# Eight-core DeltaNet and attention trunk: the buffer of diagonal blocks refilled in two halves of rows, fewer and wider transfers around the block solve, and a planned order for SyncE

## The chip, the cores and the metric

The program runs on all 8 cores of one Trainium2 chip. Each core computes the last 128 of the tokens that it is given (core 0 tokens 0 to 127, core 7 tokens 896 to 1023) and works alone; there is no exchange between cores. The metric is the device time of the slowest core in microseconds. The granted clock in the profile is the share of TensorE's full speed that the chip granted in a stretch: 1.00 is 2.4 GHz and 0.50 is 1.2 GHz.

## The reference

Two layers follow one another, each ending in `x <- LayerNorm(alpha * x + mixer(x))`. Layer 0 is a gated DeltaNet with 8 heads of width 128, layer 1 a sliding-window attention. The change touches layer 0 alone. Cut to what matters there:

```
qkv, z, beta, a = split(x @ w_in)
q, k, v = split(silu(causal_conv4(qkv)))          # 8 heads each, width 128
g  = -exp(a_log) * softplus(a + dt_bias);  gc = cumsum(g) in a chunk
decay = exp(gc_i - gc_j) for j <= i
lmat  = strictly_lower((beta k) k^T * decay)
u, w  = triangular_solve(I + lmat, [beta v, beta k exp(gc)])
for each chunk n:                                 # state: 128 x 128
    v_new = u_n - w_n @ state
    o_n   = (q_n exp(gc)) @ state + (q k^T * decay) @ v_new
    state = state * exp(g_last) + k_dec_n^T @ v_new
out = (rmsnorm(o) * norm_g * silu(z)) @ w_out
```

The kernel uses chunks of 128 tokens, 8 of them, which gives the same result as chunks of 64.

## The kernel before

**Work of layer 0.** The projection `x @ w_in` is cut in 24 tiles of 128 columns (k, v and q of 8 heads). `TILE_ORDER` lists them in the order of computing; each k and v tile is two groups of 512 tokens, a q tile one group of 260. Each group is 24 matmuls on TensorE (PE, L775: three passes of float32r parts over 8 slices of rows). ScalarE (ACT) evacuates a group twice (L1139, L1143) and takes a tanh (L1150), VectorE (DVE) does three taps and the product of the convolution (L1356, L1373). Weights come by DMA (`fetch_slice`, L507) and are split in a high part on ACT (L538) and a low part on DVE (L547).

**The chain of one head h.** From the finished keys PE makes turned keys (L828) and key products (L836). The decays come through DRAM into the one buffer `decay`, are masked on GpSimd (POOL, L700, `mask_decay`) and exponentiated on ACT (L1193). DVE forms from them the matrices `nT[h % 2]` (L1450, the step KK), which must wait until the levels of head h-2 are done with that buffer. SyncE (SP) then moves the 32 diagonal 32 x 32 blocks of `nT` to DRAM (L645, "gather", four transfers, one for each group of 32 partitions) and from there into the one buffer `blocks` (L651, "load", four transfers, each of the whole list of blocks to 32 partitions). POOL inverts all blocks at once: it sets `inverse[h % 2]` to an identity (L717, L720), raises `sc_rk` to a power (L724), and runs 31 steps m of a product and a sum (L730, L733), each waiting for the last ("the solve"). At m = 3 it masks the decays of head h+1. Step m reads row m of `blocks`. After the solve it scales `v_tok[h % 2]` (L706, `scale_values`), which needs the values of head h, and the program goes on with head h+1.

**From the solve to the scan.** `scatter_inverse(h)` on SP writes the inverse to DRAM (L630, four transfers of 32 partitions, in runs of 128 bytes), waits for them, and places the blocks in `xT[h % 2]` (L637, four transfers). DVE turns blocks (L1497, the step X), and PE, ACT and DVE combine the blocks in four levels (PE L869, L874, L880, L884; DVE L1504 to L1511). The scan of head h is then 8 chunks of three products in a chain: keys with state (PE L895, DVE L1519), solve (PE L909, ACT L1242), update (PE L923, DVE L1530). `v_tok[h % 2]` is free for head h+2 when the last solve product of head h is done; then DVE turns the values of head h+2 (L1488) and ACT sends them out and in again through DRAM (L519, L524). After the last chunk of head 7 follow the last output products (L947) and the LayerNorm of layer 0.

**What sets the order.** `plan()` (L270) is run when the program is built. It takes the lists of steps made by `steps_of_first_layer`, with a cost for each step, what it waits for, and a rank for each list, and walks them greedily; the orders that come out for PE, ACT and DVE (`PE_PLAN`, `ACT_PLAN`, `DVE_PLAN`) are fixed from then on. POOL's order is written out by hand, and so is SP's: for each h gather(h), load(h), then scatter and placing of h-1. Load(h) waits for the landing of gather(h) and for the end of the solve of h-1, since that solve still reads `blocks`:

```
sp.wait_ge(S["s_pin"], 64 * (h + 1))
if h:
    sp.wait_ge(S["s_inv"], h)
```

After the last head SP waits for the last solve product of head 6 (`wait_solved(sp, GH - 2)`, L657) before it loads what the LayerNorm and layer 1 need (L659 to L661 and further weights).

## Time and profile before

| | us |
|---|---|
| three runs, median | 530.67 |
| three runs, lowest and highest | 529.9, 531.93 |
| the profiled execution | 530.58 |
| its slowest core, core 5, span from first to last instruction | 528.7 |
| its other cores | 514.7 to 525.7 |

All rows are of core 5 in the profiled execution. 1.9 us lie around its span (530.58 - 528.7). The profile gives the busy time of each engine, who waited for whom, each transfer's issue and its time to landing, and a chain of work followed back from the last instruction. A duration in it is that of one execution, and an instruction on POOL is told roughly.

### The profile page before, as it was taken

What the parts mean: (1) busy time and instruction counts of PE and PEld (TensorE: products, weight loads), DVE (VectorE), ACT (ScalarE), POOL (GpSimd) and SP (SyncE); (2) the same over time, 40 slices, a digit from 0 to 9 for tenths busy, and PEclk for the clock granted to TensorE, in tenths of its full rate; (3) what the DMA queues carried; (4) which work ended last, traced back from release to release, by engine and by line L of the source; (5) the groups of instructions that cost most, each with busy time, mean ns of one, the idle gap of its engine ahead of it and who ended that gap; (6) DMA issues with size and microseconds to landing.
All of it is one profiled execution on the core that took longest, in us unless ns stands there. A gap on an engine that the chain in (4) does not pass through costs nothing.

```text
span 528.7 us, 9246 instructions; the slowest of 8 cores (514.7 to 528.7 us)
## 1 busy us (share of the span) xinstructions
PE 456.7 (86%) x3137; PEld 373.1 (71%) x3137; DVE 387.7 (73%) x759; ACT 258.6 (49%) x702; POOL 285.0 (54%) x610
## 2 busy tenths in 40 slices
PE   0899979998977899899999999989489876869983
PEld 0567868876966688778888887768378764657962
DVE  0677797868834786987898989896655548997864
ACT  1576646536614447357456466443423423746740
POOL 2001148878868588588388888788300012395810
PEclk9999989999997999999999999978759968998978
DMA  6724245361251440550641613734717335665411
GB/s 189 222 77 126 83 133 164 120 140 41 51 139 42 130 100 11 171 131 24 168 119 60 161 51 105 190 97 128 210 42 262 98 79 171 218 183 152 133 41 40
DMA packets 51358, 63.48 MB, mean 120 GB/s; under 512 B 30256, under 2 KB 35952, under 8 KB 51312
## 3 DMA queue, kind: packets, MB, share of 16 engines
q10 hardware_dynamic: 14880, 34.15, 21.2%
q1 hardware_dynamic: 36432, 28.75, 20.3%
q8 instruction: 25, 0.41, 0.3%
q14 instruction: 21, 0.17, 0.1%
HBM read 56.03 MB, written 6.85 MB: 119 GB/s over the span
## 4 chain that ended last, share of the span: by engine, by line
PE 46%; DVE 17%; POOL 12%; DMA 11%; ACT 6%; issue 5%; ACTq 1%; SPq 1%; DVEq 0%; POOLq 0%
PE ps L775 16%; POOL rank L730 6%; POOL inverse L733 5%; PE ps L947 4%; DMA v_tok<-in_xt 4%; DMA blocks<-blocks_in 3%; DVE conv L1356 3%; DVE w_lo L547 3%; PE ps L909 3%; PE ps L1097 3%; PE ps L923 2%; PE ps L895 2%; PE ps L790 2%; PE ps L991 2%; DMA w_raw<-in_wa 1%
## 5 line engine op out<-in xcount | busy, mean ns | idle before, releaser
L775 PE MATMUL ps<-act_hi,w_hi 128*128 128x512 f32 (+1 forms) x320 | 123.2, 385 | 7.3 <-DVE w_lo L547 3.7
L775 PE MATMUL ps<-act_hi,w_lo 128*128 128x512 f32 (+1 forms) x320 | 124.3, 388 | 0.0
L775 PE MATMUL ps<-act_lo,w_hi 128*128 128x512 f32 (+1 forms) x320 | 123.9, 387 | 0.0
L730 POOL TENSOR_TENSOR rank<-inverse,blocks 128x60 f32<-128x60 f32 (+24 forms) x248 | 97.3, 392 | 46.2 <-DMA blocks<-blocks_in 27.9
L733 POOL TENSOR_TENSOR inverse<-inverse,rank 128x60 f32<-128x60 f32 (+24 forms) x248 | 93.6, 377 | 19.4
L1356 DVE SCALAR_TENSOR_TENSOR conv<-xs,convw,conv 128x512 f32<-128x512 f32 (+1 forms) x120 | 89.0, 741 | 8.8 <-ACT xs L1143 6.5
L538 ACT ACTIVATE w_hi<-w_raw 128x512 fp32r<-128x512 f32 x132 | 76.3, 623 | 33.4 <-PE ps L775 10.2
L547 DVE TENSOR_TENSOR w_lo<-w_raw,w_hi 128x512 fp32r<-128x512 f32 x102 | 71.5, 728 | 13.4 <-ACT w_hi L538 13.0
L775 PEld LDWEIGHTS ps<-act_hi,w_hi 128*128 128x128 f32 x320 | 61.3, 192 | 16.9 <-DVE w_lo L547 4.7
L775 PEld LDWEIGHTS ps<-act_hi,w_lo 128*128 128x128 f32 x320 | 61.3, 192 | 7.8
L775 PEld LDWEIGHTS ps<-act_lo,w_hi 128*128 128x128 f32 x320 | 61.1, 191 | 8.1
L547 POOL TENSOR_TENSOR w_lo<-w_raw,w_hi 128x512 fp32r<-128x512 f32 x30 | 40.7, 1390 | 31.0 <-ACT w_hi L538 31.0
L1242 ACT ACTIVATE v_new<-ps,sc_cj 128x128 f32<-128x128 f32 x64 | 23.5, 367 | 64.2 <-PE ps L909 63.3
L1150 ACT ACTIVATE th<-conv 128x512 f32<-128x512 f32 (+1 forms) x40 | 23.4, 586 | 26.4 <-DVE conv L1356 25.0
L700 POOL TENSOR_SCALAR_AFFINE_SELECT decay<-decay 128x1024 f32<-128x1024 f32 x8 | 9.4, 1173 | 48.3 <-DMA decay<-gc_rows 47.3
L909 PE MATMUL ps<-resid,xT 128*128 128x128 f32 x112 | 25.7, 314 | 9.2 <-DVE resid L1519 9.0
L1519 DVE SCALAR_TENSOR_TENSOR resid<-ps,sc_nexp,v_tok 128x128 f32<-128x128 f32 x56 | 19.5, 347 | 18.4 <-PE ps L895 18.0
L1139 ACT ACTIVATE conv<-ps,convw 128x512 f32<-128x512 f32 (+1 forms) x40 | 25.5, 636 | 15.4 <-DVE kT L1373 5.7
L1530 DVE SCALAR_TENSOR_TENSOR state<-state,sc_elast,ps 128x128 f32<-128x128 f32 x48 | 16.5, 344 | 22.2 <-PE ps L923 21.7
L923 PE MATMUL ps<-v_new,k_dec 128*128 128x128 f32 x112 | 24.8, 307 | 9.0 <-ACT v_new L1242 9.0
L909 PEld LDWEIGHTS ps<-resid,xT 128*128 128x128 f32 x112 | 20.4, 204 | 16.2 <-DVE resid L1519 13.4
L923 PEld LDWEIGHTS ps<-v_new,k_dec 128*128 128x128 f32 x112 | 20.9, 207 | 13.7 <-ACT v_new L1242 11.0
(232 smaller groups left out, 930.2 us busy)
## 6 DMA issues: line engine op xcount, KB each, us to landing
w_raw<-in_w_tiles ACTq DMA_DIRECT2D x24, 512.0 KB, 3.8
w_raw<-in_wb SPq DMA_DIRECT2D x16, 512.0 KB, 4.6
blocks<-blocks_in SPq DMA_DIRECT2D x32, 128.0 KB, 3.1
v_turn<-v_tok ACTq DMA_DIRECT2D x8, 512.0 KB, 2.7
v_tok<-v_turn ACTq DMA_DIRECT2D x32, 128.0 KB, 3.3
w_raw<-in_wa ACTq DMA_DIRECT2D x8, 512.0 KB, 4.1
w_raw<-in_a_w_out ACTq DMA_DIRECT2D x8, 512.0 KB, 3.9
w_raw<-in_b_w_out SPq DMA_DIRECT2D x8, 512.0 KB, 3.7
```

The costliest lines, as they stand in the source:

```text
L538: act.activation(w_hi[ring_slot(n)][:, cut], w_raw[raw_slot(n)][:, cut], ACT.Copy).then_inc(S["s_whi"], 1)
L547: low = eng.tensor_tensor(w_lo[ring_slot(n)][:, cut], w_raw[raw_slot(n)][:, cut], w_hi[ring_slot(n)][:, cut].bitcast(F32), ALU.subtract)
L730: inner.next(pool.tensor_tensor(part, x[:, 0:rows, m:m + 1].broadcast_to([P, rows, w]), blocks[:, m:m + 1, m + 1:32].broadcast_to([P, rows ...
L733: last = pool.tensor_tensor(x[:, 0:rows, m + 1:32], x[:, 0:rows, m + 1:32], part, ALU.add)
L775: mm = pe.matmul(ps[:, g % 2, 0:WIDTH[g]], lhs[:, k * P:(k + 1) * P], rhs[:, k, cols], start=(i == 0), stop=(i == GROUP - 1))
L909: pe.matmul(scan.y.rearrange("p (a i) -> p a i", a=4), xT[h % 2][:, c, :], rhs, start=True, stop=True).then_inc(S["s_y" + scan.tail], 1)
L923: pe.matmul(scan.su, k_dec[h % KEY_RING][:, c, :], scan.v_new, start=True, stop=True)\
L947: mm = pe.matmul(ps[:, OUT_BANKS[t][half], :], (oT_hi, oT_lo)[part][:, h, t * P:(t + 1) * P], w, start=(h == 0 and i == 0), stop=(h == GH ...
L1139: act.activation(conv[b][:, :], ps[:, g % 2, CONV_K if kind == "q" else 0:WIDTH[g]], ACT.Copy, scale=convw[:, CONV_K - 1, tile:tile + 1])
L1150: act.activation(th[:, 0:conv[b].shape[1]], conv[b][:, :], ACT.Tanh).then_inc(S["s_th"], 1)
L1242: act.activation(scan.v_new, scan.y, ACT.Copy, scale=sc["cj"][:, h, b:b + 1])\
L1356: ins = dve.scalar_tensor_tensor(conv[b][:, :], xs[b][:, first:first + wide], convw[:, k, tile:tile + 1], conv[b][:, :], ALU.mult, ALU.add)
```

## The change

- `blocks` is loaded in two halves of rows (0 to 15 and 16 to 31), each by one transfer to all 128 partitions in place of four of 32 partitions. The first half of head h+1 may be loaded as soon as the solve of head h has used its row 15 (a count on POOL's own semaphore, `rows_used`); the second half as before after the end of that solve. The solve waits for the first half at its start and for the second at m = 16.
- The inverse is written to DRAM by one transfer of 128 partitions in place of four of 32.
- Both `inverse` buffers are set to identities once at the start. One is copied to DRAM (`blank`), and after the inverse of head h has been placed, SP copies `blank` into its buffer for head h+2. The memsets between two heads on POOL go.
- SP's order comes from the planner too: two lists, `out` (scatter, placing) ahead of `into` (decays, gather, load). ACT's, DVE's and PE's lists have new ranks, some steps new costs, and `TILE_ORDER` is another.

The core of the diff (the other ranks, costs and counts left out):

```diff
-    "k0 k1 v0 q0 q1 v1 k2 q2 k3 v2 q3 v3 "
-    "k4 v4 k5 q4 v5 q5 k6 k7 v6 q6 q7 v7").split()]
+    "k0 k1 k2 v0 q0 q1 v1 v2 k3 q2 v3 k4 "
+    "q3 k5 v4 q4 k6 v5 v6 k7 q5 q6 v7 q7").split()]
...
+            sp.wait_ge(S["s_const"], 16)
+            sp.dma_start(blank, inverse[0][:, :, :]).then_inc(S["s_blank"], 16)
...
+            def load_blocks(h, half):
+
+                sp.wait_ge(S["s_pin"], 64 * (h + 1))
+                if h and half:
+                    sp.wait_ge(S["s_inv"], h)
+                elif h:
+                    sp.wait_ge(S["s_pool"], rows_used(h - 1, 16))
+                rows = slice(16 * half, 16 * (half + 1))
+                sp.dma_start(blocks[:, rows, :], blocks_in[h % 2][:, rows, :].partition_broadcast(4))\
+                  .then_inc(S["s_pb" + "01"[half]], 16)
...
                 sp.wait_ge(S["s_inv"], h + 1)
-                for g in range(4):
-                    sp.dma_start(blocks_out[h % 2][:, g:32:4, :], inverse[h % 2][32 * g:32 * g + 32, :, :]).then_inc(S["s_pout"], 16)
-                sp.wait_ge(S["s_pout"], 64 * (h + 1))
+                sp.dma_start(blocks_out[h % 2].rearrange("k (j g) i -> g k j i", g=4), inverse[h % 2][:, :, :])\
+                  .then_inc(S["s_pout"], 16)
...
+                if h + 2 < GH:
+                    sp.dma_start(inverse[h % 2][:, :, :], blank).then_inc(S["s_xi"], 16)
...
-                inner.next(pool.memset(x[:, :, :], 0.0))
-                inner.wait()
-                for g in range(4):
-                    inner.next(pool.memset(flat[32 * g:32 * g + 32, g:256:36], 1.0))
-                inner.wait()
-
                 pool.wait_ge(S["s_ak"], h + 1)
...
-                pool.wait_ge(S["s_pb"], 64 * (h + 1))
+                pool.wait_ge(S["s_pb0"], 16 * (h + 1))
                 for m in range(31):
+                    if m == 16:
+                        pool.wait_ge(S["s_pb1"], 16 * (h + 1))
```

The first place is POOL between the solves of heads 0 and 1. Before:

```order
L733 TENSOR_TENSOR inverse0<-inverse0,rank1 128x8
L706 TENSOR_TENSOR v_tok0<-v_tok0,sc_rk 128x1024
L717 MEMSET inverse1 128x256
L720 MEMSET inverse1 32x8 x4
L724 TENSOR_TENSOR sc_rk<-sc_rk,powers 128x8
L730 TENSOR_TENSOR rank1<-inverse1,blocks 128x31
```

And now, at the same place:

```order
L769 TENSOR_TENSOR inverse0<-inverse0,rank1 128x8
L742 TENSOR_TENSOR v_tok0<-v_tok0,sc_rk 128x1024
L752 TENSOR_TENSOR sc_rk<-sc_rk,powers 128x8
L766 TENSOR_TENSOR rank1<-inverse1,blocks 128x31
L769 TENSOR_TENSOR inverse1<-inverse1,rank1 128x31
```

Five memsets between two solves are gone, at this and the six further places of the kind.

The second place is SP's queue around the end of the solve of head 1. Before:

```order
L645 DMA blocks_in<-nT0 32x8x32 x4
L651 DMA blocks<-blocks_in 32x1024 x4
L630 DMA blocks_out<-inverse1 256x1x32 x4
L637 DMA xT1<-blocks_out 32x8x32 x4
L645 DMA blocks_in<-nT1 32x8x32 x4
```

And now:

```order
L639 DMA blocks_in<-nT0 32x8x32 x4
L650 DMA blocks<-blocks_in 128x1x512
L656 DMA blocks_out<-inverse1 4x256x32
L650 DMA blocks<-blocks_in 128x1x512
L667 DMA xT1<-blocks_out 32x8x32 x4
L670 DMA inverse1<-blank 128x256
```

The gather of head 2 and the first load of head 2 still stand ahead of the scatter of head 1; the second half of the load stands behind it, where the whole load stood ahead. It is so for every head.

The third place is PE in the scan of head 7, where the rows with `xT0` and `resid0` are of head 6 and `kT2` is its last use of the state. Before:

```order
L909 MATMUL ps<-v_tok1,xT1 128x128
L936 MATMUL ps<-ident,o_all 128x128 x4
L923 MATMUL ps<-v_new1,k_dec3 128x128
L895 MATMUL ps<-state0,kT2 128x128
L895 MATMUL ps<-state1,kT3 128x128
L909 MATMUL ps<-resid0,xT0 128x128
```

And now, five chunks further on in the scan of head 7:

```order
L931 MATMUL ps<-state1,kT3 128x128
L931 MATMUL ps<-state0,kT2 128x128
L945 MATMUL ps<-resid1,xT1 128x128
L945 MATMUL ps<-resid0,xT0 128x128
L959 MATMUL ps<-v_new1,k_dec3 128x128
```

The last solve product of head 6, for which SP waits before the loads for the LayerNorm, stood behind the first chunk of head 7 and stands now in its sixth. In front of the first level product of heads 0 to 7 (L869 before, L905 now) PE's order had 374, 496, 586, 692, 806, 928, 960 and 960 projection matmuls, and has 330, 452, 558, 664, 760, 888, 960 and 960.

## Rows read from the trace of the kernel before

**Rows 1.** The page, chain of work that ended last, shares by engine.

```profile
PE 46%; DVE 17%; POOL 12%; DMA 11%; ACT 6%; issue 5%; ACTq 1%; SPq 1%; DVEq 0%; POOLq 0%
```

**Rows 2.** Waits of POOL: who waited for whom, us in total, times, longest.

```profile
POOL rank L730 <- DMA blocks<-blocks_in: 27.9, 7, 16.2
POOL v_tok L706 <- DMA v_tok<-v_turn: 24.3, 4, 8.4
```

**Rows 3.** Timeline of POOL: start us, duration us, what, idle time before.

```profile
71.70 0.42 POOL L730 TENSOR_TENSOR rank<-inverse,blocks 128x31 f32<-128x31 f32 x1 [16.20 <-DMA blocks<-blocks_in]
...
146.17 0.54 POOL L733 TENSOR_TENSOR inverse<-inverse,rank 128x8 f32<-128x8 f32 x1
...
148.51 0.31 POOL L717 MEMSET inverse<- 128x256 f32 x1
...
149.55 2.02 POOL L724 TENSOR_TENSOR sc_rk<-sc_rk,powers 128x8 f32<-128x8 f32 x1
155.04 0.24 POOL L730 TENSOR_TENSOR rank<-inverse,blocks 128x31 f32<-128x31 f32 x1 [3.48 <-DMA blocks<-blocks_in]
...
370.51 0.54 POOL L733 TENSOR_TENSOR inverse<-inverse,rank 128x8 f32<-128x8 f32 x1
379.47 1.91 POOL L706 TENSOR_TENSOR v_tok<-v_tok,sc_rk 128x1024 f32<-128x1024 f32 x1 [8.42 <-DMA v_tok<-v_turn]
```

**Rows 4.** The eight solves: window, busy us (instructions) of PE, PEld, DVE, ACT, POOL; clock.

```profile
113.10:146.70 33.60, 32.08 (x274) 26.80 (x273) 26.53 (x55) 17.90 (x57) 28.74 (x64) 1.00 0.17 44
155.00:179.00 24.00, 18.34 (x184) 14.59 (x183) 11.32 (x31) 8.95 (x29) 19.11 (x63) 0.86 0.16 51
...
sum 237.80, PE 222.99 PEld 186.25 DVE 187.02 ACT 122.06 POOL 198.85; mean PE 27.87 PEld 23.28 DVE 23.38 ACT 15.26 POOL 24.86
```

**Rows 5.** Timeline of SP's queue: start us, time in issue us, line, transfer, count.

```profile
178.86 1.79 SPq L645 DMA_DIRECT2D blocks_in<-nT  x4
185.11 1.70 SPq L651 DMA_DIRECT2D blocks<-blocks_in  x4
186.86 2.46 SPq L630 DMA_DIRECT2D blocks_out<-inverse  x4
190.75 1.92 SPq L637 DMA_DIRECT2D xT<-blocks_out  x4
217.14 1.79 SPq L645 DMA_DIRECT2D blocks_in<-nT  x4
...
371.08 2.47 SPq L630 DMA_DIRECT2D blocks_out<-inverse  x4
375.28 1.79 SPq L637 DMA_DIRECT2D xT<-blocks_out  x4
398.70 0.36 SPq L659 DMA_DIRECT2D v_tok<-in_x_tok  x1
```

**Rows 6.** Timeline of DVE, head 2: step X, and the last level copy.

```profile
201.95 0.43 DVE L1497 STREAM_TRANSPOSE xr<-xT 32x256 f32<-32x256 f32 x1
...
212.79 0.82 DVE L1511 COPY xT<-ps 64x256 f32<-64x256 f32 x2
```

**Rows 7.** Stretches between first level products, columns as in Rows 4.

```profile
240.60:276.30 35.70, 35.44 (x301) 30.21 (x300) 30.23 (x67) 21.10 (x65) 23.77 (x63) 1.00 0.43 115
...
349.70:384.70 35.00, 27.69 (x210) 21.63 (x210) 24.84 (x52) 13.85 (x32) 22.15 (x51) 0.76 0.52 155
...
sum 404.00, PE 368.32 PEld 305.67 DVE 302.33 ACT 199.24 POOL 240.94; mean PE 36.83 PEld 30.57 DVE 30.23 ACT 19.92 POOL 24.09
```

**Rows 8.** Timeline of PE: the first level product of head 7.

```profile
384.73 1.06 PE L869 MATMUL ps<-xr,nT 32*32 32x32 f32 x32
```

**Rows 9.** The chain in order of time: start us, us, eight projection matmuls.

```profile
194.21 1.85 PE ps L775 x8
```

**Rows 10.** Line L630 (scatter), its 32 transfers: time from issue to landing.

```profile
DMA to landing us min/median/max: 2.0/3.1/6.8
```

**Rows 11.** The page, DMA issues: count, KB each, median us to landing.

```profile
v_turn<-v_tok ACTq DMA_DIRECT2D x8, 512.0 KB, 2.7
```

89 lines of the change are left out of this document (55 added, 34 removed).

## The prediction

> **What bounds the kernel now.** I began with the chain of work that ended last [rows 1]. It spends 46% of the span on PE, 12% on POOL and 11% on DMA, so no single engine is the bound, and the question is which chain sets the end of layer 0. The waits of POOL come next [rows 2]: it stood 27.9 us for `blocks` and 24.3 us for the values. The timeline of POOL [rows 3] shows where. The first solve starts at 71.70, the last ends at 371.05 (370.51 + 0.54), and the first level product of head 7 runs at 384.73 [rows 8]. What follows (levels, the scan of head 7, output products, all of layer 1) hangs on that product. So I cut the execution in three: up to 71.7, the 299.3 us of eight solves with what lies between them, and the rest. The 299.3 us are 237.8 us of solves [rows 4], 27.9 - 16.2 = 11.7 us of waits for `blocks` in six places, 24.3 - 8.4 = 15.9 us of waits for values in three places, and the work between solves, some 34 us.
>
> PE looks full beside it, but is not full everywhere. From 31 to 435 us it is busy for 368.3 of 404 us, in the stretch of head 4 for 35.44 of 35.70, and in the last one before head 7's levels for 27.7 of 35.0 at a granted clock of 0.76 [rows 7]. So there is room on PE, 35.7 us of idle time and what the clock costs (in that last stretch about 0.24 x 27.7 = 6.6 us), though little of it in heads 3 to 5. A shorter chain on POOL can be used only as far as PE keeps up.
>
> **POOL between solves.** The memsets of the second place of the order go. From the first of them to the power behind them is 149.55 - 148.51 = 1.04 us [rows 3]; seven such places give 7.3 us, all on POOL's chain. Term: -7.3 us.
>
> **The waits for blocks.** Before, the load could start only at the end of the solve, and the 5 us of other work on POOL hid most of it; 11.7 us stayed over in six places, as the 3.48 us before the solve of head 2 [rows 3]. Now the first half may go at m = 16, about half of a 30 us solve before its end, if the gather has landed. In the before trace the gather of head 4 is issued at 217.14 and that of head 3 at 178.86 [rows 5], each right at the end of a solve (179.0 for head 2), and the load follows 6.2 us later (185.11). That would be too late to help, but the gather waits for KK, KK for the levels of two heads earlier, and those start earlier now: the order puts 28 to 46 fewer projection matmuls in front of them in heads 0 to 5, and one takes 1.85 / 8 = 0.23 us [rows 9], so 6 to 11 us less PE work. I take the waits as gone. Term: -11.7 us, between 0 and that. The second half is needed 14 us after the solve begins and is issued before it begins, so its wait costs nothing; that cover is gone only if it landed over 14 us late, against 6.8 us for the slowest transfer of the line [rows 10].
>
> **The waits for values.** `v_tok` of head h is free when head h-2's last solve product is done, so these 15.9 us belong to levels and scan and not to POOL. Levels that start 6 to 11 us earlier shift the scans forward, but solves that come closer ask for the values earlier too. Between 0 and -15.9 us, I take half. Term: -8 us.
>
> **Solves that get longer.** A solve has the same instructions in every head, yet it took 24.0 us where DVE was busy 11.3 us and 33.6 us where DVE was busy 26.5 us [rows 4]. If the same work on DVE is packed in less time, the solves of heads 2 to 7 move towards the long form. The mean now is 237.8 / 8 = 29.7 us. If six of them came to 31 to 32 us that would be +6 us to +12 us; the lower end is 0. Term: +6 us.
>
> **Transfers made single.** The load was four issues in 1.70 us, now one. The scatter was four issues in 2.46 us [rows 5], and from its first issue to the placing passed 375.28 - 371.08 = 4.2 us. What one transfer with all 1024 runs of 128 bytes takes the trace does not show. From below, the whole of `v_turn`, 16 times a quarter scatter in bytes but in long runs, lands in 2.7 us [rows 11], and a quarter of the scatter in 3.1 us in the median [rows 10]; from above, the slowest quarter took 6.8 us, with 0.6 us of issue 7.4 us. I take 5.5 us, near the middle, since four times the short runs go in one transfer: +1.3 us on the way from solve to levels. In heads 0 to 6 PE's backlog covers it; in head 7 it lies bare. The same doubt holds for the first load of head 0, where three issues less save 1.3 us and a slower transfer may cost as much: +0.5 us. Term: +1.8 us.
>
> **SP's order, the copies of the identity, the new ranks.** The first scatter stands behind a gather and a half load as before (second place of the order), so only the issue time of a whole load, 1.7 us, leaves its way, and POOL no longer depends on it. The copy of `blank` is 128 KB behind the placing and has a whole solve to land, as has the one at the start; POOL's wait for it is covered by that solve. The last solve product of head 6 now stands in the sixth chunk of head 7 (third place). SP's loads for the LayerNorm wait for it: they went at 398.70 [rows 5], well before the end of layer 0, and will go about 20 us later in relation to that end; the remaining chunks and the last output products still cover them, and if that cover were gone it would cost 3 us. The new lists of ACT, DVE and PE can be a poor fit: each engine keeps a fixed order, and one late step holds all behind it. I put 4 us for that, from 0 to 20. Term: +4 us.
>
> **The sum.** -7.3 - 11.7 - 8 + 6 + 1.8 + 4 = -15.2 us. Against the profiled execution's own 530.58 us that gives 515.4 us; the median of the runs shown is 530.67, so the two can be read as one. PE would have to give back 15 of its 36 us of idle time and what the clock costs. The ends of this case's own terms give about 508 to 521 us.
>
> **A rule that speaks against the change.** The scatter's output is written with the four groups outermost, `4x256x32` in the second place of the order, where a quarter was `256x1x32`, and the load has a source repeated four times. The Trainium skill, "DMA: Bandwidth & Descriptors", section "Rules for kernel authors", says that an outermost dimension of fewer than 16, and it names a leading broadcast, confines the whole transfer to at most that many of the DMA engines. By that rule both single transfers would run on a quarter of the engines; no run here shows it yet.
>
> **Rivals.**
> - *Narrow transfers.* The single scatter and load run on fewer queues than four separate ones and take the 7.4 us of the upper bound. That is 3.2 us more than now on head 7's way to the levels and about 2 us more at the first load, in place of the 1.8 us of the sum, and some of the gain on the waits for values goes, some 1 us: 515.4 - 1.8 + 5.2 + 1 = 519.8 us. For it speaks the shape of the transfers, against it that `v_turn` moves 512 KB in one transfer in 2.7 us. The rule named above would bring this about.
> - *PE and DVE are the bound in heads 3 to 5.* PE has 0.26 us of idle time in the stretch of head 4 [rows 7]. Then nothing of these three heads' share of the first three terms comes in, 3/7 of 27 us = 11.6 us, and waits for values take the place of waits for `blocks`, but the solves there keep their length (+3 us given back): 515.4 + 11.6 - 3 = 524 us.
> - *All of it comes in.* All waits for values go and solves grow little, the order fits: 515.4 - 8 - 3 - 3 = 501 us.
> - *No change that can be measured.* What POOL gains is waited away for values, 27 us less, with solves as long as now: the time stays at 528 to 533 us.
> - *Slower.* The scatter of head h stands in SP's queue behind the gather of head h+1. In heads 2 to 5 this is a loop of its own: load 185.11, scatter 186.86, placing 190.75, X 201.95, last level copy 212.79, gather 217.14, and the next load 6.2 us later [rows 5, 6], 38.2 us in all. If KK stays late, so that the first half load can't use its freedom, the loop sets the period still. It then has 1.7 - 0.4 = 1.3 us less of load issue and the single scatter's S in place of the 3.9 us from scatter to placing: 36.9 - 3.9 + S = 33.0 + S. It is longer than now from S = 5.2 us on. With 7.4 us it is 2.2 us longer in each of six heads, and head 7's way 3.2 us, 16 us in all, against some 4 us saved on heads 0 and 1: 530.6 + 12 = 543 us. Against it: the order starts the levels earlier.
>
> **How the numbers follow.** Chances: the forecast 0.38 (515.4 us, own range 508 to 521), narrow transfers 0.20 (520), PE and DVE the bound 0.12 (524), all of it 0.10 (501), no change 0.08 (528 to 533), slower 0.12 (543). A measurement of this kernel can tell some 0.5%, 2.7 us, from no change. Faster by more than that: 0.38 + 0.20 + 0.12 + 0.10 = 0.80; within it 0.08; slower 0.12. The range from 502 to 530 leaves out the slower case and about half of the fastest, 0.17 in all.
>
> **What would show it.** In the profile after: no wait of POOL for `blocks` but the first; 7 us less of memsets between solves; the waits for values about 8 us in place of 15.9; a sum of the eight solves near 244 us; the last solve ending near 355 us and head 7's first level product near 370; the scatter from its issue to the placing 5.5 us; PE's granted clock above 0.76 before head 7. The forecast is wrong if the gathers are still issued at the end of the solves, if POOL's waits for values grow by what those for `blocks` shrink, or if PE waits in the middle heads for steps that its new order holds back.

## The result, and the profile after

The changed kernel takes 542.36 us in the median (541.03 to 548.6, four runs) where the kernel before takes 531.3 us on the same chip. The ratio is 1.0255, with a 95% interval of 1.0202 to 1.0309: slower, where 515.4 us and a faster kernel were forecast. (Medians in this document are over all runs of a kernel; the ratios leave disturbed runs out and are what is compared, so the two can differ by some tenths of a per cent.)

The profiled execution took 548.6 us; the rows are of its slowest core, core 0, with a span of 546.9 us. It is the longest of the four runs, 6 us above their median, so its rows show the loss somewhat too large. The page's chain that ended last, by engine and by line, answers to [rows 1]:

```profile
PE 38%; DMA 25%; DVE 16%; POOL 6%; ACT 5%; issue 5%; SPq 4%; ACTq 0%; DVEq 0%; POOLq 0%
DMA blocks_out<-inverse 11%; PE ps L811 9%; DMA blocks_in<-nT 6%; PE ps L983 4%; DMA xT<-blocks_out 4%; PE ps L826 3%; POOL inverse L769 3%; POOL rank L766 3%; PE ps L1133 2%; PE ps L945 2%; SPq L667 2%; DMA k_dec<-in_xt 2%; DVE w_lo L554 2%; PE ps L931 2%; PE ps L795 2%
```

DMA went from 11% to 25% of the chain and POOL from 12% to 6%. The largest single line of the chain is now the scatter, `blocks_out<-inverse`, with 11% of the span, some 60 us. It was not in the list of the largest before. The waits (who waited for whom, us in total, times, longest) answer to [rows 2]:

```profile
POOL v_tok L742 <- DMA v_tok<-v_turn: 54.5, 7, 13.2
DVE xr L1533 <- DMA xT<-blocks_out: 29.6, 7, 7.5
POOL rank L766 <- DMA blocks<-blocks_in: 26.9, 5, 15.8
PE ps L905 <- DVE xr L1534: 20.6, 6, 6.6
```

Behind the first one, the waits for `blocks` went from 11.7 us to 26.9 - 15.8 = 11.1 us, so they did not go. The waits for values doubled, from 24.3 to 54.5 us. And PE waits 20.6 us for the turned blocks of the step X, where the kernel before waits 0.3 us for them. The timeline of SP's queue (start, time in issue, line, transfer, count) for heads 2 and 3 and at the end of layer 0 answers to [rows 5]:

```profile
166.79 1.78 SPq L639 DMA_DIRECT2D blocks_in<-nT  x4
172.38 0.53 SPq L650 DMA_DIRECT2D blocks<-blocks_in  x1
172.95 0.55 SPq L656 DMA_DIRECT2D blocks_out<-inverse  x1
173.60 10.86 SPq L650 DMA_DIRECT2D blocks<-blocks_in  x1
186.38 1.79 SPq L667 DMA_DIRECT2D xT<-blocks_out  x4
...
435.23 0.36 SPq L686 DMA_DIRECT2D v_tok<-in_x_tok  x1
```

From the scatter's issue to its placing passed 186.38 - 172.95 = 13.4 us in head 2, against 3.9 us before. In heads 1 to 6 it was 7.7, 13.4, 9.5, 7.8, 9.8 and 10.7 us, 9.8 in the mean, against 5.1 before. The load of the second half, issued right behind the scatter, stood 10.86 us in issue itself; the usual issue of one transfer is 0.5 us.

The first level products (timeline of PE, heads 1, 2, 6 and 7) answer to [rows 8]:

```profile
153.42 0.69 PE L905 MATMUL ps<-xr,nT 32*32 32x32 f32 x32 [1.03 <-DVE xr L1534]
...
193.68 0.69 PE L905 MATMUL ps<-xr,nT 32*32 32x32 f32 x32
...
360.72 0.69 PE L905 MATMUL ps<-xr,nT 32*32 32x32 f32 x32 [2.72 <-DVE xr L1534]
...
398.09 1.06 PE L905 MATMUL ps<-xr,nT 32*32 32x32 f32 x32
```

Before, they were at 165.66, 203.72, 349.72 and 384.73. The changed kernel is 12 us ahead in head 1 and 10 us ahead in head 2. Then it takes 360.72 - 193.68 = 167.0 us for four heads where the kernel before takes 146.0, and it is 13.4 us behind in head 7. The stretch from head 2 to head 3, and the sum of the four, in the view of windows (columns as in rows 4) answer to [rows 7]:

```profile
193.68:237.48 43.80, 37.46 (x314) 32.30 (x313) 29.92 (x70) 23.67 (x80) 29.59 (x77) 0.94 0.27 74
...
sum 167.04, PE 147.42 PEld 125.08 DVE 122.19 ACT 80.64 POOL 108.84; mean PE 36.85 PEld 31.27 DVE 30.55 ACT 20.16 POOL 27.21
```

PE is idle for 6.3 of 43.8 us from head 2 to head 3, where it was idle for 2.9 of 36.9 us before. Over the four heads it is idle for 167.0 - 147.4 = 19.6 us, against 146.0 - 137.6 = 8.4 us before. That is 11.2 of the 21 us. The other 9.8 us are PE's own busy time: 1198 matmuls in place of 1175, and a granted clock of 0.93 to 0.96 in place of 1.00 in each of the four stretches. The eight solves themselves became shorter; the sum of their windows answers to [rows 4]:

```profile
sum 224.81, PE 195.48 PEld 162.71 DVE 153.78 ACT 105.46 POOL 185.94; mean PE 24.44 PEld 20.34 DVE 19.22 ACT 13.18 POOL 23.24
```

So 21 us are lost in the middle heads, and the chain there runs through transfers. Three things in the change could cause it: the single scatter, the single loads, and the new order. The experiments take them apart. (The halves and the copies of the identity stay in e1 to e3, so they are not the cause if one of these runs wins the time back.)

### The profile page after: what moved, and what is told of

Same layout as the page of the kernel before. It is cut to its first block, busy times and chain, and to the rows that moved or that the text cites. A ratio compares the mean times of both kernels' runs of the same rounds, so it can differ in the third digit from the quotient of the medians.

```text
span 546.9 us, 9199 instructions; the slowest of 8 cores (526.7 to 546.9 us)
## 1 busy us (share of the span) xinstructions
PE 464.0 (85%) x3137; PEld 378.8 (69%) x3137; DVE 385.1 (70%) x759; ACT 260.5 (48%) x702; POOL 270.0 (49%) x580
## 4 chain that ended last, share of the span: by engine, by line
PE 38%; DMA 25%; DVE 16%; POOL 6%; ACT 5%; issue 5%; SPq 4%; ACTq 0%; DVEq 0%; POOLq 0%
DMA blocks_out<-inverse 11%; PE ps L811 9%; DMA blocks_in<-nT 6%; PE ps L983 4%; DMA xT<-blocks_out 4%; PE ps L826 3%; POOL inverse L769 3%; POOL rank L766 3%; PE ps L1133 2%; PE ps L945 2%; SPq L667 2%; DMA k_dec<-in_xt 2%; DVE w_lo L554 2%; PE ps L931 2%; PE ps L795 2%
## 5 line engine op out<-in xcount | busy, mean ns | idle before, releaser
L811 PE MATMUL ps<-act_hi,w_hi 128*128 128x512 f32 (+1 forms) x320 | 125.5, 392 | 2.9 <-DVE w_lo L554 2.2
L811 PE MATMUL ps<-act_lo,w_hi 128*128 128x512 f32 (+1 forms) x320 | 126.3, 395 | 0.0
L766 POOL TENSOR_TENSOR rank<-inverse,blocks 128x60 f32<-128x60 f32 (+24 forms) x248 | 89.4, 360 | 45.1 <-DMA blocks<-blocks_in 26.9
L1392 DVE SCALAR_TENSOR_TENSOR conv<-xs,convw,conv 128x512 f32<-128x512 f32 (+1 forms) x120 | 92.1, 768 | 9.7 <-ACT xs L1179 7.7
L769 POOL TENSOR_TENSOR inverse<-inverse,rank 128x60 f32<-128x60 f32 (+24 forms) x248 | 88.6, 357 | 19.4
L554 DVE TENSOR_TENSOR w_lo<-w_raw,w_hi 128x512 fp32r<-128x512 f32 x102 | 68.8, 706 | 10.3 <-ACT w_hi L545 10.1
L811 PEld LDWEIGHTS ps<-act_lo,w_hi 128*128 128x128 f32 x320 | 62.3, 195 | 8.1
L742 POOL TENSOR_TENSOR v_tok<-v_tok,sc_rk 128x1024 f32<-128x1024 f32 x8 | 17.2, 2145 | 54.5 <-DMA v_tok<-v_turn 54.5
L931 PE MATMUL ps<-state,kT 128*128 128x128 f32 x112 | 25.4, 313 | 8.7 <-DVE state L1566 7.1
L931 PEld LDWEIGHTS ps<-state,kT 128*128 128x128 f32 x112 | 20.3, 205 | 14.3 <-DVE state L1566 10.9
```

What stands on the lines that cost most here:

```text
L554: low = eng.tensor_tensor(w_lo[ring_slot(n)][:, cut], w_raw[raw_slot(n)][:, cut], w_hi[ring_slot(n)][:, cut].bitcast(F32), ALU.subtract)
L766: inner.next(pool.tensor_tensor(part, x[:, 0:rows, m:m + 1].broadcast_to([P, rows, w]), blocks[:, m:m + 1, m + 1:32].broadcast_to([P, rows ...
L769: last = pool.tensor_tensor(x[:, 0:rows, m + 1:32], x[:, 0:rows, m + 1:32], part, ALU.add)
L811: mm = pe.matmul(ps[:, g % 2, 0:WIDTH[g]], lhs[:, k * P:(k + 1) * P], rhs[:, k, cols], start=(i == 0), stop=(i == GROUP - 1))
L931: pe.matmul(scan.ks, kT[h % KEY_RING][:, c * P:(c + 1) * P], scan.state, start=True, stop=True)\
L1392: ins = dve.scalar_tensor_tensor(conv[b][:, :], xs[b][:, first:first + wide], convw[:, k, tile:tile + 1], conv[b][:, :], ALU.mult, ALU.add)
```

## The experiments

In each, "scatter to placing" is the time from the first issue of `blocks_out<-inverse` to the first issue of `xT<-blocks_out` in SP's queue, the mean of heads 1 to 6. The profile shows no landing for the single loads and for the single scatter in four groups, so this is the measure; the placing comes as soon as the scatter has landed, unless SP is held in between by the issue of a load or, in `wait_solved`, by the scan. It is given for the slowest core, whose rows are shown, and as the range of this mean over the eight cores. The kernel before took 531.2 us beside e1 to e4, 531.0 beside e5, f1, f2 and b3, and 528.9 beside i1, i2 and f4, so the ratios compare better than the times.

| kernel | scatter | 1st half | 2nd half | scatter to placing, us | over the cores | us | ratio (95%) |
|---|---|---|---|---|---|---|---|
| changed | single | single | single | 9.8 | 8.4 to 9.8 | 542.4 | 1.0255 (1.0202 to 1.0309) |
| e1 | four | single | single | 7.2 | 6.4 to 7.2 | 530.2 | 0.9971 (0.992 to 1.0023) |
| e2 | four | four | four | 5.1 | 4.9 to 5.8 | 526.0 | 0.9879 (0.9785 to 0.9974) |
| e3 | single | four | four | 5.5 | 5.4 to 6.2 | 525.2 | 0.9879 (0.9736 to 1.0021) |
| f1 | single | four | single | 5.9 | 5.1 to 6.3 | 526.1 | 0.9898 (0.9847 to 0.9949) |
| f2 | single | single | four | 9.4 | 8.4 to 9.4 | 531.9 | 1.0015 (0.9977 to 1.0052) |
| before | four | whole, in four | | 5.1 | 4.6 to 5.8 | 531.3 | |
| e4 | single | whole, in four | | 6.6 | 5.7 to 6.9 | 533.1 | 1.0022 (0.9973 to 1.007) |
| e5 | single | whole, single | | 14.8 | 14.5 to 15.5 | 570.3 | 1.0736 (1.0667 to 1.0805) |

### e1: the scatter in four again

```diff
-                sp.dma_start(blocks_out[h % 2].rearrange("k (j g) i -> g k j i", g=4), inverse[h % 2][:, :, :])
+                for g in range(4):
+                    sp.dma_start(blocks_out[h % 2][:, g:32:4, :], inverse[h % 2][32 * g:32 * g + 32, :, :])
```

> The changed kernel with one edit: the scatter of the inverse is four transfers of 32 partitions again, as in the kernel before; the loads of the two halves stay single. Theory N (narrow transfers): the single scatter, whose outermost dimension has size 4, took 7.7 to 13.4 us from issue to placing in the profile after (heads 1 to 7) where the four took 3.9 to 8.4 us before, and the second-half load behind it sat 5 to 11 us in issue. With four transfers the stretch from scatter to placing is 4 to 6 us again, the load behind it issues in about 0.6 us, and since the loop is passed about five times with 4 to 6 us less in each the kernel takes about 518 us (512 to 526). Theory O (order): the new tile order, queue ranks and SyncE's planned order cost the time, and the long scatter only fills a wait that is there anyway; then the scatter gets shorter, its placing is no earlier than other work wants it, and the time stays at 538 to 543 us.

530.22 us. That is much better than the changed kernel, but not the 518 us that theory N gave. Scatter to placing is 7.2 us, above the 4 to 6 expected, and POOL's waits for `blocks` are still there, 29.0 us in five places. So the scatter was not the whole of it. It was much of it all the same: the ratio falls from 1.0255 to 0.9971 with the loads as single as before.

### e2: scatter and both halves in four

```diff
-                sp.dma_start(blocks[:, rows, :], blocks_in[h % 2][:, rows, :].partition_broadcast(4))
+                for g in range(4):
+                    sp.dma_start(blocks[32 * g:32 * g + 32, rows, :], blocks_in[h % 2][:, rows, :])
```

(with e1's edit as well)

> The changed kernel with both kinds of transfer split by 32 partitions again: the scatter in four, each half of the blocks in four. Everything else of the change stays (halves, identity by transfer, order, ranks). Theory N: if the single loads (outermost dimension a broadcast of 4) are slow as well, this is faster than the kernel with the scatter alone split: waits for blocks on GpSimd, 11 us behind the first in the profile after, go to under 3 us, and the time is 510 to 518 us. If the half loads are small enough to be hidden, it is within 0.5% of the kernel with only the scatter split. Theory O: 538 to 543 us.

525.99 us, and the waits for `blocks` are 17.2 us, of which the first is 16.0. The other 1.2 us fit the "under 3 us" of theory N, but 510 to 518 us were not reached. By the medians e2 is 4 us faster than e1; the intervals of the two overlap, so that the single loads cost something on their own is not shown here (i2 and f4 below show it).

### e3: the loads in four, the scatter single

The edit is the one shown for e2, alone.

> The changed kernel with only the loads of the halves split in four; the scatter stays single. Theory N with the scatter as the cause: scatter to placing stays at 8 to 13 us, and the time stays at 535 to 543 us. Were the loads the cause (each first half on the path before a solve), the time would come down to 515 to 525 us. Theory O: 538 to 543 us.

525.22 us. The interval is wide, so e3 is not told from the kernel before, but it is clearly faster than the changed kernel. This is the run that turned the first theory round. The scatter is as single as in the changed kernel, yet scatter to placing is 5.5 us. SP's queue in head 4:

```profile
253.30 0.52 SPq L657 DMA_DIRECT2D blocks_out<-inverse  x1
253.92 4.95 SPq L651 DMA_DIRECT2D blocks<-blocks_in  x4
259.44 1.79 SPq L668 DMA_DIRECT2D xT<-blocks_out  x4
```

So a single scatter takes 5 to 6 us where the load ahead of it is in four; that is the 5.5 us of the prediction. The waits, in the order of those of the changed kernel:

```profile
POOL v_tok L743 <- DMA v_tok<-v_turn: 31.0, 4, 11.9
DVE xr L1534 <- DMA xT<-blocks_out: 7.9, 3, 4.4
POOL rank L767 <- DMA blocks<-blocks_in: 15.7, 1, 15.7
```

The waits for `blocks` are gone but for the first, as the prediction wanted, and VectorE's for the placed inverse are 7.9 us in place of 29.6. The first level products of heads 2, 6 and 7:

```profile
192.35 0.69 PE L906 MATMUL ps<-xr,nT 32*32 32x32 f32 x32
...
338.45 0.69 PE L906 MATMUL ps<-xr,nT 32*32 32x32 f32 x32
...
373.35 1.06 PE L906 MATMUL ps<-xr,nT 32*32 32x32 f32 x32
```

Heads 2 to 6 take 146.1 us, the 146.0 of before to a tenth. The view of windows for that stretch (the sum of its four parts):

```profile
sum 146.10, PE 141.34 PEld 119.79 DVE 126.47 ACT 80.92 POOL 115.88; mean PE 35.33 PEld 29.95 DVE 31.62 ACT 20.23 POOL 28.97
```

PE does as many matmuls there as in the changed kernel (1197 and 1198). It is idle for 4.8 us in place of 19.6, and busy for 141.3 us in place of 147.4, since the granted clock is 0.99 and not 0.93 to 0.96. So of the 21 us that came back, 14.8 us were idle time of PE, and 6.1 us PE's busy time at the lower clock.

With the loads in four the whole 21 us are gone. That does not make them the loads' doing alone: e1 keeps the single loads, takes four transfers for the scatter, and its heads 2 to 6 take 345.8 - 192.2 = 153.6 us, so 13 of the 21 us are gone there as well. Most of the loss needs both.

### e4: the kernel before, with the scatter alone single

```diff
-                for g in range(4):
-                    sp.dma_start(blocks_out[h % 2][:, g:32:4, :], inverse[h % 2][32 * g:32 * g + 32, :, :])
+                sp.dma_start(blocks_out[h % 2].rearrange("k (j g) i -> g k j i", g=4), inverse[h % 2][:, :, :])
```

> The kernel before with one edit: the scatter of the inverse as one transfer in place of four. Theory N: scatter to placing goes from 3.9 to 8.4 us to 8 to 12 us, about 5 us more in each pass of the loop load, scatter, placing, X, levels, gather; that loop was 38.2 us with 5.2 us to spare, so most of it counts in heads 2 to 7: 545 us (538 to 560). Theory O: the transfer is no longer, or its extra time is hidden; within 0.5% of 530.7 us.

533.13 us, ratio 1.0022 with an interval across 1. The 545 us of theory N did not come. SP's queue in head 2:

```profile
185.62 0.52 SPq L629 DMA_DIRECT2D blocks_out<-inverse  x1
190.64 2.02 SPq L637 DMA_DIRECT2D xT<-blocks_out  x4
```

5.0 us against 3.9 us in head 2, and 6.6 against 5.1 in the mean: the single scatter costs 1.1 to 1.5 us, which this kernel hides. Theory N, with the scatter as the slow transfer, had fallen. The new one, theory P, says that a single load holds the single scatter that is issued behind it.

### e5: the kernel before, with scatter and load single

```diff
-                for g in range(4):
-                    sp.dma_start(blocks[32 * g:32 * g + 32, :, :], blocks_in[h % 2])
+                sp.dma_start(blocks[:, :, :], blocks_in[h % 2].partition_broadcast(4))
```

(with e4's edit as well)

> The kernel before with two edits: the scatter of the inverse and the load of the blocks are one transfer each in place of four. With the scatter alone made single this kernel took 533.1 us against 531.2, within the measurement, and its scatter reached its placing in 5 to 6.7 us in heads 2 to 6: the single scatter alone is not slow. Theory P (pile-up): a single load (outermost dimension of 4) and a single scatter use the same few DMA engines, so that the scatter issued right behind the load waits for it; then scatter to placing is 8 to 13 us here as in the changed kernel, and the time is 540 to 550 us. Theory M (mixing): what makes the scatter long in the changed kernel is the second-half load issued behind it, or the changed order of work, neither of which is here; then scatter to placing stays at 5 to 7 us and the time at 531 to 536 us.

570.28 us, 7.4% slower than the kernel before, with no other part of the change in it. Theory P holds and was too mild. The same place in SP's queue:

```profile
190.87 0.53 SPq L650 DMA_DIRECT2D blocks<-blocks_in  x1
191.44 0.55 SPq L629 DMA_DIRECT2D blocks_out<-inverse  x1
204.82 1.79 SPq L637 DMA_DIRECT2D xT<-blocks_out  x4
```

The scatter that took 5.0 us behind a load in four takes 13.4 us behind a single one. In heads 1 to 6 it takes 14.8 us in the mean, against 6.6 us in e4. How many DMA engines such a load uses can be read where nothing else is in flight. In the view of windows (the last two columns are the share of the core's 16 DMA engines that is busy, and GB/s) the load of head 2 stands alone from 193 to 196 us:

```profile
193.00:196.00 3.00, 3.00 (x18) 2.56 (x17) 1.96 (x6) 1.33 (x3) 0.00 (x0) 1.00 0.26 82
```

0.26 of 16 engines is 4 engines' worth. The waits:

```profile
POOL rank L729 <- DMA blocks<-blocks_in: 78.6, 8, 22.4
DVE xr L1496 <- DMA xT<-blocks_out: 40.5, 7, 9.9
```

The size fits roughly too. A whole load of 512 KB ahead adds 14.8 - 6.6 = 8.2 us to the scatter; a half of 256 KB adds 9.8 - 5.9 = 3.9 us (the changed kernel against f1). As means over all eight cores the two are 8.7 and 3.1 us.

### f1 and f2: one half in four, the other single

The edit of e2 for the first half alone (f1) and for the second half alone (f2).

> The changed kernel with only the first half's load in four transfers; the scatter and the second half's load stay single. With both halves in four it took 525.2 us, and scatter to placing was 4.7 to 6.7 us in heads 1 to 6. Theory P: the load issued just ahead of the scatter is what holds it; with that load wide, scatter to placing is again 5 to 7 us, and the time is 525 to 530 us. Theory M: the load issued behind the scatter shares its DMA engines and holds it; then scatter to placing stays at 8 to 12 us and the time at 537 to 543 us.

> The changed kernel with only the second half's load in four transfers; the scatter and the first half's load stay single. Theory P: the scatter still sits behind the single load of the first half, 8 to 12 us to its placing, time 537 to 543 us. Theory M: the scatter is 5 to 7 us, time 525 to 530 us.

f1 takes 526.11 us with 5.9 us from scatter to placing, f2 531.89 us with 9.4 us. That is theory P on the scatter: the load ahead of it holds it, the load behind does not. The ranges over the cores, 5.1 to 6.3 and 8.4 to 9.4, do not meet. SP's queue in head 4, first f1, then f2:

```profile
255.02 0.55 SPq L661 DMA_DIRECT2D blocks_out<-inverse  x1
255.67 2.31 SPq L655 DMA_DIRECT2D blocks<-blocks_in  x1
259.93 1.80 SPq L672 DMA_DIRECT2D xT<-blocks_out  x4
```

```profile
250.92 0.54 SPq L655 DMA_DIRECT2D blocks<-blocks_in  x1
251.50 0.60 SPq L661 DMA_DIRECT2D blocks_out<-inverse  x1
252.21 6.73 SPq L652 DMA_DIRECT2D blocks<-blocks_in  x4
259.50 2.79 SPq L672 DMA_DIRECT2D xT<-blocks_out  x4
```

On the time f2 missed its 537 to 543 us: with the same long scatter it is 10 us faster than the changed kernel. The two differ only in the second half's load, which stands right ahead of the placing. In the waits for the placed inverse the changed kernel has 29.6 us, f2 17.2:

```profile
DVE xr L1538 <- DMA xT<-blocks_out: 17.2, 7, 5.7
```

So it looks as if the pile-up happens twice in a head. The first half's load holds the scatter, and the second half's load holds what is behind it, the placing. It fits that from the placing to the first level product the changed kernel takes 7.1 us in the mean of heads 1 to 6 and f2 5.3 us. Alone the second costs about nothing (f1 against e3, 0.9 us) and the first about 7 us (f2 against e3); together they cost 17 us. (By the ratios, which compare each with the kernel before on its own chip: 0.2%, 1.4% and 3.8%.) The changed kernel is slower than f2, and f2 than f1, beyond the intervals; between f1 and e3 no difference is shown. So the costs do not add up. I read it so that what one delay costs depends on how much room the other has left; no run shows this by itself.

### i1: the scatter ahead of the load

In SP's planned order each first half's load is exchanged with the scatter behind it (heads 0 to 6); all transfers stay single.

```diff
+            for n in range(len(SP_PLAN) - 1):
+                (a, ha, halfa), (b, hb, _) = SP_PLAN[n:n + 2]
+                if a == "load" and halfa == 0 and b == "scatter":
+                    SP_PLAN[n:n + 2] = SP_PLAN[n + 1], SP_PLAN[n]
```

> The changed kernel, all its transfers single, with one exchange in SyncE's planned order: the scatter of head h is issued ahead of the first half's load of head h+1 (in heads 1 to 6), no longer behind it. Theory P in the form that the scatter waits for the packets of the load ahead of it: scatter to placing comes back to 5 to 7 us, though both loads behind it are single still, and the time is 525 to 532 us; the load of the first half is then some 5 us later in the heads in which both are ready together, which GpSimd waits for. Theory S (sharing, whichever is first): the loads behind it slow the scatter as well, scatter to placing stays at 8 to 12 us, and the time at 537 to 543 us.

543.86 us, ratio 1.0273 (1.0219 to 1.0328). Theory P is right on the scatter again, 6.0 us in the mean, and wrong on the time. Now both single loads stand between scatter and placing:

```profile
181.62 0.56 SPq L656 DMA_DIRECT2D blocks_out<-inverse  x1
182.28 4.18 SPq L650 DMA_DIRECT2D blocks<-blocks_in  x2
188.06 1.91 SPq L667 DMA_DIRECT2D xT<-blocks_out  x4
```

The delay moved to whoever is behind them. The waits of that kernel:

```profile
POOL rank L770 <- DMA blocks<-blocks_in: 51.2, 7, 16.0
DVE xr L1537 <- DMA xT<-blocks_out: 29.4, 5, 10.1
```

The solves of heads 1 and 2 also lose their early load, since it must wait for the end of the solve ahead, and POOL waits 8.08 and 5.81 us there. So this order of SP's queue does not make up for narrow transfers; others were not tried.

### i2 and f4: one transfer that is not narrow

The scatter can be one transfer and wide. DRAM then holds 128 rows of 1 KB, one for each partition, and the placing reads them with one dimension more. i2 is the changed kernel with that alone, f4 has the loads in four as well.

```diff
-    blocks_out = nc.dram_tensor("blocks_out", [2, NT * 4, 32, 32], F32).ap()
+    blocks_out = nc.dram_tensor("blocks_out", [2, P, NT, 32], F32).ap()
...
-                sp.dma_start(blocks_out[h % 2].rearrange("k (j g) i -> g k j i", g=4), inverse[h % 2][:, :, :])
+                sp.dma_start(blocks_out[h % 2], inverse[h % 2][:, :, :])
...
-                                 blocks_out[h % 2].rearrange("(c b) j i -> b j c i", b=4)[b])
+                                 blocks_out[h % 2].rearrange("(g c b) j i -> b j g c i", b=4, c=8)[b])
```

> The changed kernel with the scatter one transfer still, behind the same single load, but into a DRAM layout of 128 rows of 1 KB, one for each partition, so that its outermost dimension is 128 in place of 4; the placing reads that layout with one dimension more. If the few engines that an outermost dimension of 4 leaves are what makes load and scatter pile up: scatter to placing 4 to 7 us, time 525 to 532 us, much like the changed kernel with the scatter in four (530.2 us). If the number of transfers or their place in the queue matters and not the outermost dimension: scatter to placing 8 to 12 us and 537 to 543 us. The placing may be longer by its smaller outermost dimension (8 in place of 32); then the landing of xT rises above 3.3 us.

> The changed kernel with no transfer of the loop narrow: the two halves in four transfers each, the scatter one transfer of 128 rows of 1 KB. The changed kernel with wide loads alone took 525.2 us and with loads and scatter in fours 526.0 us. If the scatter in rows is shorter than the four (4.5 to 6 us) and its chain counts: 521 to 525 us. If TensorE and VectorE set the end by then: 524 to 527 us. If the placing with its smaller outermost dimension is longer: 527 to 531 us.

i2 takes 525.51 us, ratio 0.9935 (0.9897 to 0.9972), with 5.6 us from scatter to placing behind the same single load (4.9 to 6.5 us over the cores). The number of transfers is the changed kernel's, and so is the place in the queue; what differs is the outermost dimension, 128 for 4, and the runs, 1 KB for 128 bytes. The two can't be told apart by this run alone. That the load's width counts is shown by e3 and f2, where the runs of 128 bytes are the same and only the load ahead differs. This scatter has a landing in the view of transfers (KB, median us from issue to landing):

```profile
blocks_out<-inverse SPq DMA_DIRECT2D x8, 128.0 KB, 5.9
```

In f4, where the loads are in four, the same scatter lands after 2.4 us. So a single load holds a wide transfer behind it too, by 3.5 us here; the transfer that is held need not be narrow. The kernel's time hardly suffers from it, though.

f4 takes 520.96 us, ratio 0.9844 (0.9804 to 0.9883), and beats the kernel before. It is also 0.9% faster than i2, beyond both intervals: this is what the single loads cost on their own. Its scatter (time from issue to landing, lowest, median, highest):

```profile
DMA to landing us min/median/max: 1.7/2.4/4.6
```

Scatter to placing is 3.1 us in the mean (3.1 to 4.7 over the cores). The placing of head 3 in SP's queue, with its longer issue:

```profile
216.77 2.83 SPq L668 DMA_DIRECT2D xT<-blocks_out  x4
```

The first level products of heads 2 and 7:

```profile
190.85 0.69 PE L906 MATMUL ps<-xr,nT 32*32 32x32 f32 x32
...
373.13 1.07 PE L906 MATMUL ps<-xr,nT 32*32 32x32 f32 x32
```

They stand where those of e3 stand, within 1.5 us, though from scatter to placing it is 2.4 us shorter in the mean. In this profile, then, shorter transfers no longer bring the middle heads forward.

### b3, g1, b2, j1: the other parts

b3 is the kernel before with the new `TILE_ORDER`, ranks and costs for PE, ACT and DVE, and nothing else. g1 is e3 with the tile order and those three plans of before. b2 is the kernel before with the identity by transfer alone:

```diff
+                if h + 2 < GH:
+                    sp.dma_start(inverse[h % 2][:, :, :], blank).then_inc(S["s_xi"], 16)
...
-                inner.next(pool.memset(x[:, :, :], 0.0))
-                inner.wait()
-                for g in range(4):
-                    inner.next(pool.memset(flat[32 * g:32 * g + 32, g:256:36], 1.0))
-                inner.wait()
```

j1 is b3 with the scatter in rows.

> The kernel before with only the changed tile order and the changed plan of TensorE, ScalarE and VectorE (queue ranks, costs, landings); SyncE's loop, the transfers in fours, the single refill and the memsets are those of before. Theory O in its weak form (the new order costs, and with the transfers in fours the rest of the change pays for it): 533 to 540 us. If the new order is neutral: within 0.5% of 531 us. If it is the order that brings the 6 us which the changed kernel gains once its transfers are in fours: 524 to 527 us.

> The changed kernel with the loads in four transfers (525.2 us as measured, scatter single), and with the tile order and the plans of TensorE, ScalarE and VectorE put back to those of the kernel before; the halves, the identity by transfer and SyncE's planned order stay. It is the other half of the run with only the new order in the kernel before (527.7 us against 531.0). If the gain of the changed kernel with wide loads comes from the halves and the identity (12 us of waits for blocks, 7 us of memsets): 524 to 527 us here. If it comes from the order of work alone: within 0.5% of 531 us. If halves and order each bring some and add up: 527 to 529 us.

> The kernel before with one part of the change: the identity comes by a transfer from DRAM behind the placing, in place of five memsets a head; order, loads and scatter are those of before. The prediction counts 7.3 us for it: 523.5 us if GpSimd's chain sets the end. If GpSimd then only waits longer for the blocks or the values, since these are set by TensorE and VectorE: within 0.5% of 531 us, with the waits for blocks or values some 7 us longer than 27.9 and 24.3 us.

> The kernel before with the new tile order and plans and with the scatter as one transfer of 128 rows of 1 KB; the single refill of the blocks in four transfers, the memsets and SyncE's loop stay as before. The changed kernel with all transfers wide took 0.984 of the kernel before, the new order alone 0.996. If the order and the shorter scatter carry the gain: 519 to 523 us (0.981 to 0.988). If halves and identity by transfer carry it: 525 to 529 us (0.992 to 1.0), with waits for blocks and five memsets a head still there.

| kernel | ratio | 95% interval |
|---|---|---|
| b3, new order alone | 0.9960 | 0.9912 to 1.0008 |
| g1, halves and identity, order of before | 1.0036 | 0.9993 to 1.0079 |
| b2, identity by transfer alone | 0.9962 | 0.9910 to 1.0014 |
| j1, new order and scatter in rows | 0.9896 | 0.9852 to 0.9940 |
| f4, all of these with halves and identity | 0.9844 | 0.9804 to 0.9883 |

The new order costs nothing; if anything, it gains. Halves and identity without it bring nothing in g1. POOL waits 41.2 us for `blocks` and 29.3 us for values there. The longest wait for `blocks` behind the first, 13.2 us in head 6, belongs to a load that SP's planned order puts behind the placing of head 5. So g1 has an order for SP that does not fit the rest, and does not show what the halves are worth with one that does. A gain of 7.3 us from b2 would be a ratio of 0.9862, and its interval ends at 0.9910. Whether halves and identity add anything to j1 stays open, since the intervals of j1 and f4 overlap.

### h0 and h1: what any gain on POOL is worth

```diff
-                    w, rows = 31 - m, m // 4 + 1
+                    w, rows = 31 - m, 1
```

This is in the kernel before (h0) and in e3 (h1). Part of the solve is left out.

> The same measuring edit in the kernel before: each pair of the solve on one row of blocks in place of one to eight, part of the solve left out. It bounds from above what any gain on GpSimd can bring in the old order. If GpSimd's chain sets the end before: under 515 us. If it does not: 524 to 531 us, and the 23 us that the prediction took from GpSimd's chain never could come in whole.

> A measuring kernel: the changed kernel with the loads in four transfers, in which each of the solve's 248 pairs of operations works on one row of blocks in place of one to eight, so part of the solve is left out and each solve is some 12 to 15 us long in place of 27; all instructions, waits and transfers stay. If GpSimd's chain still sets the end at 525 us, 8 to 12 us a head less of it takes the time to 500 us or below. If TensorE and VectorE set it (the chain of that run has 55% TensorE, 17% VectorE and 5% GpSimd), GpSimd's waits grow by what the solves lose and the time stays at 518 to 526 us.

The solves shrank less than I expected: the two lines of the solve in h0 are busy for

```profile
L730 POOL TENSOR_TENSOR rank<-inverse,blocks 128x31 f32<-128x31 f32 (+30 forms) x248 | 74.8, 302 | 53.3 <-DMA blocks<-blocks_in 35.0
L733 POOL TENSOR_TENSOR inverse<-inverse,rank 128x31 f32<-128x31 f32 (+30 forms) x248 | 74.8, 302 | 19.4
```

which is 149.6 us in place of 97.3 + 93.6 = 190.9 us before, 41.3 us less. The time came down to 523.56 us, ratio 0.9863 (0.9761 to 0.9964): some 7 us for 41, and by the interval 2 to 13. That is close below the 524 to 531 us expected if POOL's chain does not set the end. In h1 the same two lines lose 189.4 - 151.3 = 38.1 us against e3, and the time goes from 525.22 to 519.13 us; the intervals of the two ratios (h1: 0.9711 to 0.9869) overlap. Where the rest went is one row of h1's waits, against 31.0 us in e3:

```profile
POOL v_tok L743 <- DMA v_tok<-v_turn: 65.1, 7, 16.2
```

34.1 of the 38.1 us became a longer wait for values. The first level product of head 7 came no earlier:

```profile
374.58 1.06 PE L906 MATMUL ps<-xr,nT 32*32 32x32 f32 x32
```

It was at 373.35 in e3. So in the order of e3 POOL does not set the pace of the levels and scans of the middle heads. In the kernel before it does in part: h0 has this product at 374.8, where it was at 384.7. That PE and DVE do is what remains, and the chain of e3 that ended last says the same (PE 55%, DVE 17%, POOL 5%); no run took work off PE or DVE to test it.

## Why the prediction was wrong

**The step that failed** is "Transfers made single", a term of +1.8 us. Its value for the scatter by itself, 5.5 us, was about right: 5.0 us in head 2 of e4 and 6.6 in the mean, 5.5 us in the mean of e3. In the changed kernel it was 9.8 us in the mean. What the term left out is that the scatter does not stand by itself. Ahead of it in the queue stands a load that is narrow too, and behind it the next one, with the placing behind that. Priced one by one (1.3 us for the scatter, 0.5 for the load) these transfers look harmless; together they cost 17 us. The scatter alone costs nothing that can be measured (e4, e3 against e2), the loads alone 0.9% (i2 against f4), and both at once 3.8% (the changed kernel against e3). I had one transfer in view, the one with the short runs, where the pair counts. The term also said that PE's backlog covers the longer way in heads 0 to 6. It does not: PE waits 20.6 us for the step X in six places, in place of 0.3 us.

**The rule.** This case's runs now bear out the rule of the Trainium skill that the prediction quoted as speaking against the change: while e5's broadcast load is alone in flight, the busy share of the 16 engines is 0.26, a quarter, and e5 takes 570 us against e4's 533 us for nothing but that load in one piece. The same page, "DMA: Bandwidth & Descriptors", section "Why a DMA increments its semaphore by 16 and not by 1", adds that transfers issued by SP or ACT on fewer engines take the lowest-numbered of the sixteen. By that, load and scatter go to the same four engines and queue there, which fits what f1, f2 and i1 show from outside; how many were busy can be read, which ones can't.

**The rivals.** "Narrow transfers" was the right cause with the wrong price. It took 7.4 us for the scatter as the upper bound from transfers that stood alone, and gave 519.8 us. "Slower" had the right mechanism, the loop load, scatter, placing, X, levels, gather, with a period of 33.0 + S. Measured, S was 9.5 us in head 3, which gives 42.5 us, and the stretch from head 2's to head 3's levels took 43.8 us. That its 543 us lies next to the measured 542.4 is in part luck: S was 9.8 us in the mean and not 7.4, while the first heads saved 10 to 12 us and not 4 before the loop took hold. I gave this rival 0.12 with the argument that the order starts the levels earlier; that holds for heads 0 to 2 and not behind them.

**POOL between solves**, -7.3 us: the memsets are gone (580 instructions on POOL in the profile after, 610 before), but b2 brings 0.4% (from 0.9% to none) and not 1.4%. Where the rest went is not shown.

**The waits for blocks**, -11.7 us: in the changed kernel 11.1 us were left. With wide loads they are gone (e3: only the first of 15.7 us). So the row was forecast rightly but for the narrow loads; what it is worth was not. The reason given for it did not come in, though. The prediction named as a sign of failure that gathers are still issued at the end of the solves, and they are: those of heads 3 to 7 at 166.8, 209.9, 256.9, 299.4 and 338.4 us, where the solves ahead of them end at 169.9, 214.0, 253.5, 298.7 and 339.9. The first half was never loaded at m = 16 there. That is also the condition which the prediction set for its loop in "Slower".

**The waits for values**, -8 us: they grew, to 54.5 us in the changed kernel and to 31.0 us in e3. This was the second wrong step. Three terms were taken from POOL's chain, 27 us in all, and added up as if POOL set the end. In h0 and h1, 38 to 41 us less of POOL's work are worth some 6 to 7 us. The rival "PE and DVE are the bound in heads 3 to 5" (524 us) is where e3 and e2 came out, at 525.2 and 526.0 us. Its evidence was in the rows: 0.26 us of idle time on PE in the stretch of head 4 [rows 7].

**Solves that get longer**, +6 us: they got shorter, 224.8 us in place of 237.8. That fits the relation in [rows 4]: DVE is busy for 153.8 us during the eight solves, in place of 187.0. In f4, where PE and DVE wait less, the eight solves last 234.8 us.

**SP's order, the copies, the new ranks**, +4 us: b3 shows no cost (0.9960). SP's loads for the LayerNorm went at 435.23, some 36 us later than the 398.70 of before, of which the late head 7 explains 13. From the first level product of head 7 to the last instruction pass 546.9 - 398.1 = 148.8 us, and 528.7 - 384.7 = 144.0 us before; in e3 it is 521.1 - 373.35 = 147.7 us. So 4 to 5 us may hang on these later loads or on the scan's new order. In the profiles of the other runs this stretch is 142.8 us (e1) to 148.5 us (f2) with the new order and 140.6 us (e4) to 146.6 us (h0) with the old one. It is some 3 us longer in the mean with the new order, but the two ranges overlap, and no run was made for it: it stays open.

**The range**, 508 to 521 us, is not what the terms' own ends give. With these (-7.3; -11.7 to 0; -15.9 to 0; 0 to +12; +1.8 to the rival's +5.2; 0 to +20) the sum runs from about 497 to 560 us. The measured 542.4 us lies inside that, so the range stated was narrower than the terms allow.

## What to carry to other kernels

Before merging transfers into one, look at the outermost dimension of both sides: a source that is broadcast four times, or four groups ahead of the rows, makes the transfer narrow. Price it not alone but with the transfers queued ahead of it and behind it, for narrow ones pile up: each looked harmless by itself here. It was enough to widen one of the pair. A single transfer that is wide does exist, at the price of another layout in DRAM, and the kernel with it and with loads in four was the fastest of all.

Before adding up the waits of one engine as a gain, ask what that engine will wait for next. A measuring kernel in which its work is cut by a fifth is a cheap way to find out what the whole line of thought can bring at most.
